# The low part of every third weight block of the input projections, made on GpSimd instead of VectorE

## The chip, the core and the metric

The kernel runs on one core of a Trainium2 chip. A core has engines with instruction queues of their own: TensorE (PE in the profile, with its weight loads as PEld), VectorE (DVE), ScalarE (ACT), GpSimd (POOL) and SyncE (SP), which here issues nearly all the loads. The engines order themselves by semaphores: an instruction waits until a counter has reached a value, and everything behind it in its own queue waits too. The metric is the device time of one execution in microseconds. Before the change it is 666.17 us, the median of three runs (665.82 to 667.12).

## What is computed

One layer of a decoder trunk on 256 tokens of width 1024, in float32. What matters here is the first part, the mixer:

```python
def mixer(u, w_in, conv_w, gate_b, norm_g, w_branch_m, w_branch_a, w_out):
    proj = u @ w_in                      # u 256 x 1024, w_in 1024 x 10760
    ...                                  # q_m, k_m, v_m, o_m, gates, q_a, k_a, v_a, g_m, g_a
    hm = mlstm_chunkwise(heads(q_m), heads(k_m), heads(v_m), i_pre, f_pre)
    ...
    out, lse = dilated_window_attention(q_a, k_a, v_a, window, dilation, slopes)   # three patterns
    ...
    y = jax.nn.sigmoid(g_m) * (h_m @ w_branch_m) + jax.nn.sigmoid(g_a) * (h_a @ w_branch_a)
    return y @ w_out
```

Ahead of it `mod = silu(c) @ ada_w + ada_b` gives shifts, scales and gates (the "ada" weights). Behind it come a router and sixteen experts, which the change does not touch.

## The kernel before

**Blocks.** The weights of the projections come in 52 blocks of 512 rows by 512 columns, 1 MB each, held as 128 partitions x 2048 values. Blocks 0 to 41 (`BLK_IN` is 42) are those of `w_in`, 42 to 51 those of the branch and output projections. Float32 accuracy is had from three passes of a rounded type: a weight block w is split into `hi` (w rounded, made by ScalarE, line 505) and `lo` (w minus hi, made by VectorE, line 722), the activations likewise into `u_hi` and `u_lo`, and TensorE adds up hi·u_hi, hi·u_lo and lo·u_hi (line 1218 or 1226, 48 or 24 matmuls a block).

**Buffers.** `raw` has 4 slots for loaded blocks, `hi` and `lo` have 3 slots each. ScalarE may write `hi` of block b when block b-3 has been used (line 504). VectorE makes `lo` of block b after `hi` of block b (`hi_ready`, line 720). TensorE starts block b when `lo` of block b is there (`lo_ready`, line 1208). In the written order of each engine, `split_hi(b)` and `split_lo(b)` stand at step b-2.

**Loads.** SyncE walks through a fixed list, `STREAM`, of weight blocks and ada blocks. The item n goes into slot n mod 4, so SyncE waits until item n-4 is used up (`used_up`, line 366): for a weight block until its `lo` is made, for an ada block until VectorE has added it up. Between steps 12 and 36 sixteen ada blocks ("w27, ada, w28, ada, w29, ada, w30" at the place of interest) are in the list. VectorE works each off with four instructions of line 741, right behind the `lo` of the same step.

**Side work.** The steps also carry the two mixers, in an order written out by hand. Two of these pieces matter. At step 24 VectorE makes the masks of the attention (`masks`, lines 887 to 895). At steps 28, 31, 34 and 37 comes the score of one head group: TensorE makes it behind the block (lines 1326, 1328), VectorE adds the bias and takes the maximum (`a_max`, lines 963 to 971), ScalarE takes the exponential (`a_exp`, lines 621, 622). In ScalarE's queue `hi` of the next block but two stands behind that exponential: `a_max0` sits behind `lo` of block 30 on VectorE, `a_exp0` waits for it on ScalarE, `hi` of block 31 stands behind `a_exp0`, and `lo` of block 31 waits for that `hi`.

**GpSimd** makes some constants at the start, clears `mod` (line 487), and then waits until the last attention probabilities are made (`a_prob3`, line 489) to write two small tables.

Of the kernel before, what the change touches and what calls it, by code (L numbers as in the profile page):

```python
# [16 lines left out]
ALU = mybir.AluOpType  # L17
ACT = mybir.ActivationFunctionType
F32 = mybir.dt.float32
# [21 lines left out]
RAW, RING = 4, 3  # L41
# [25 lines left out]
NBLK = len(BLOCKS)  # L67
BLK_IN = 2 * len(IN_GROUPS)
AHEAD = RING - 1

# [25 lines left out]
for _s in range(2, NBLK):  # L98
    if _s + AHEAD < NBLK:
        STREAM.append(("w", _s + AHEAD))  # L100
    if _s in ADA_AT:
        STREAM.append(("ada", ADA_AT[_s]))
POS = {item: n for n, item in enumerate(STREAM)}
# [7 lines left out]
def build(nc, A, out):  # L111
    with ExitStack() as ctx:
# [4 lines left out]
        def at(name, kib, shape, dt=F32):  # L117
            return nc.alloc_sbuf_tensor_at(name, shape, dt, offset=base + int(kib * K))
# [12 lines left out]
        def sem(name):  # L131
            return ctx.enter_context(nc.semaphore(name))


        raw = [at(f"raw{i}", 8 * i, [P, KB, NB]) for i in range(RAW)]
        hi = [at(f"hi{i}", 32 + 8 * i, [P, KB, NB], F32R) for i in range(RING)]
        lo = [at(f"lo{i}", 56 + 8 * i, [P, KB, NB], F32R) for i in range(RING)]
# [85 lines left out]
        raw_loaded = [sem(f"raw_loaded{i}") for i in range(RAW)]  # L223
        ada_done, ada_turned = sem("ada_done"), sem("ada_turned")
        hi_ready, lo_ready, block_done = sem("hi_ready"), sem("lo_ready"), sem("block_done")
        evac_act, evac_dve = sem("evac_act"), sem("evac_dve")
        consts_ready, acc_zero = sem("consts_ready"), sem("acc_zero")
        pool_step, act_step, dve_step = sem("pool_step"), sem("act_step"), sem("dve_step")
# [90 lines left out]
        def after(eng, *events):  # L319

            for e in events:
                engine, count = where[e]
                eng.wait_ge(side_sem[engine], count)
# [36 lines left out]
        def raw_here(eng, item):  # L360
# [2 lines left out]
            eng.wait_ge(raw_loaded[n % RAW], 16 * (n // RAW + 1))  # L363
            return raw[n % RAW]

        def used_up(eng, item):

            kind, n = item
            if kind == "w":
                eng.wait_ge(lo_ready, n + 1)  # L370
            elif n in ADA_PE:
                eng.wait_ge(ada_turned, ADA_PE.index(n) + 1)
            else:
                eng.wait_ge(ada_done, ada_count(n))

        def ada_count(a):

            return ADA_DVE.index(a) + 1 if a < ADA_FIRST else a + 1 - len(ADA_PE)
# [20 lines left out]
        def _(sp):  # L399
# [50 lines left out]
            for n in range(2):  # L450
                used_up(sp, STREAM[-1])
                load_chunk(3 + n)
# [20 lines left out]
        @block.gpsimd  # L473
        def _(pool):
            step = stepper(pool, pool_step)
            step(nc.gpsimd.memset(ones[:], 1.0))
            step(nc.gpsimd.memset(neg_tri[:], 0.0))
            nc.gpsimd.affine_select(out=ident[:], in_=neg_tri[:], compare_op=ALU.not_equal, fill=1.0, base=0,
                                    pattern=[[-1, P]], channel_multiplier=1).then_inc(consts_ready, 1)
            nc.gpsimd.affine_select(out=tri_le[:], in_=ones[:], compare_op=ALU.is_ge, fill=0.0, base=0,  # L480
                                    pattern=[[1, P]], channel_multiplier=-1).then_inc(consts_ready, 1)
            pool.wait_ge(consts_ready, 2)
            nc.gpsimd.affine_select(out=neg_tri[:], in_=neg_tri[:], compare_op=ALU.is_ge, fill=NEG, base=0,
                                    pattern=[[1, P]], channel_multiplier=-1).then_inc(consts_ready, 1)

            nc.gpsimd.iota(dist_i, pattern=[[-1, T]], base=P, channel_multiplier=1).then_inc(consts_ready, 1)
            nc.gpsimd.memset(mod[:], 0.0).then_inc(acc_zero, 1)

            after(pool, "a_prob3")
            nc.gpsimd.iota(slot_id, pattern=[[1, SLOTS]], base=0, channel_multiplier=0,  # L490
                           allow_small_or_imprecise_dtypes=True).then_inc(consts_ready, 1)
            nc.gpsimd.affine_select(out=tri_lt, in_=ones[:], compare_op=ALU.is_ge, fill=0.0, base=-1,
                                    pattern=[[1, P]], channel_multiplier=-1).then_inc(consts_ready, 1)
# [3 lines left out]
        def _(act):  # L497
# [41 lines left out]
            for s in range(NBLK):  # L539
                if s + AHEAD < NBLK:  # L540
                    split_hi(s + AHEAD)
                if s == 1:
# [171 lines left out]
        def _(dve):  # L714
# [2 lines left out]
            ramp = rt[:, 15, 0, :]  # L717

            def split_lo(b):
                dve.wait_ge(hi_ready, b + 1)  # L720
                src = raw[POS[("w", b)] % RAW]
                V.tensor_tensor(lo[b % RING][:], src[:], hi[b % RING][:].bitcast(F32), ALU.subtract  # L722
                                ).then_inc(lo_ready, 1)
# [71 lines left out]
            for s in range(NBLK):  # L795
                if s + AHEAD < NBLK and s != 1:
                    split_lo(s + AHEAD)
                if s == 0:
# [232 lines left out]
            n = 0  # L1031
# [123 lines left out]
        def _(pe):  # L1155
# [37 lines left out]
            for s, (g, k0, first, end) in enumerate(BLOCKS):  # L1193
# [11 lines left out]
                if g == 25:  # L1205
                    after(pe, f"y_lo{k0 // KB}")
                x_hi, x_lo = {"bm": (hm_hi, hm_lo), "ba": (ha_hi, ha_lo), "wo": (y_hi, y_lo)}.get(kind, (u_hi, u_lo))
                pe.wait_ge(lo_ready, s + 1)
                w_hi, w_lo = hi[s % RING], lo[s % RING]
                banks = banks_of(g)  # L1210
                if channel_major:
# [312 lines left out]
```

## Time and profile before

| | us |
|---|---|
| median of three runs (lowest, highest) | 666.17 (665.82, 667.12) |
| span of the profiled execution | 663.3 |
| PE busy in the span | 630.7 |
| DVE busy | 332.2 |
| ACT busy | 243.2 |
| POOL busy | 5.6 |

The span runs from the first instruction of the profiled execution to the last, so 2.9 us of the median lie around it. A busy share is an average over the whole span; the projections take the stretch from about 28 us to 385 us, the experts that from 400 us to 650 us. What a change in one stage is worth is read from that stage, and above all from the waits of the engine that never rests there.

### The profile page before, as it was taken

Reading aid. Unit: us, or ns where it says so; the run is one execution under the profiler, and the core shown is the slowest. Engines: PE = TensorE matmul, PEld = TensorE weight load, DVE = VectorE, ACT = ScalarE, POOL = GpSimd, SP = SyncE. Lnnn points to the kernel's source line nnn. Section 1 sums busy time; section 2 is a strip of 40 time slices with the busy share of each in tenths; the row PEclk is TensorE's granted clock in tenths of the full one; section 3 lists DMA queues with packets and bytes.
Section 4 is the critical chain, followed back from the end, with each engine's and each line's share of the span. In section 5 each row is a group of like instructions: output and inputs, shape, how many; then the busy total and the mean of one; then the engine's idle time right before and its main releaser. Section 6 shows DMA issues by size and latency. Waiting matters only on the chain.

```text
span 663.3 us, 9100 instructions
## 1 busy us (share of the span) xinstructions
PE 630.7 (95%) x3817; PEld 465.4 (70%) x3817; DVE 332.2 (50%) x546; ACT 243.2 (37%) x357; POOL 5.6 (1%) x13
## 2 busy tenths in 40 slices
PE   4697999999999999999999999999999999999993
PEld 4697988999998888999998864444453535444440
DVE  3876976857679878684556551112121211111125
ACT  3415647354453476546424552021121302111121
POOL 3000000000000000000000000000000000000000
PEclk9797999999999999999999979999999999999998
DMA  9994553886678964465647796999999999999701
GB/s 316 361 379 159 191 191 127 298 274 224 221 253 271 358 223 172 136 237 191 216 166 254 260 375 229 385 389 400 387 400 387 401 387 401 387 401 387 280 1 65
DMA packets 86313, 184.76 MB, mean 279 GB/s; under 512 B 5401, under 2 KB 5505, under 8 KB 86273
## 3 DMA queue, kind: packets, MB, share of 16 engines
q1 hardware_dynamic: 83746, 184.06, 76.9%
q10 hardware_dynamic: 2528, 0.16, 0.3%
q8 instruction: 27, 0.44, 0.3%
q14 instruction: 12, 0.10, 0.0%
HBM read 183.16 MB, written 1.05 MB: 278 GB/s over the span
## 4 chain that ended last, share of the span: by engine, by line
PE 92%; DVE 4%; DMA 2%; issue 1%; ACT 0%; SPq 0%; DVEq 0%; ACTq 0%
PE ps L1218 30%; PE ps L1226 15%; PE ps L1464 8%; PE ps L1443 8%; PE ps L1444 8%; PE ps L1427 5%; PE ps L1420 5%; PE ps L1454 2%; DMA raw<-in_ada_w_dram 2%; PE ps L1289 1%; PE ps L1328 1%; PE ps L1313 1%; PE ps L1376 1%; PE ps L1275 1%; PE ps L1301 1%
## 5 line engine op out<-in xcount | busy, mean ns | idle before, releaser
L1218 PE MATMUL ps<-u_hi,hi 128*128 128x256 f32 x448 | 131.0, 292 | 9.3 <-DVE u_lo L782 9.3
L722 DVE TENSOR_TENSOR lo<-raw,hi 128x2048 fp32r<-128x2048 f32 x52 | 118.7, 2288 | 35.6 <-ACT hi L505 35.3
L1218 PE MATMUL ps<-u_lo,hi 128*128 128x256 f32 x448 | 128.8, 287 | 0.0
L1218 PE MATMUL ps<-u_hi,lo 128*128 128x256 f32 x448 | 128.7, 287 | 0.0
L505 ACT CAST hi<-raw 128x2048 fp32r<-128x2048 f32 x52 | 98.8, 1908 | 50.0 <-PE ps L1218 24.7
L1443 PE MATMUL ps<-ring,xe_t 128*64 128x512 f32 x256 | 111.6, 594 | 0.0
L1444 PE MATMUL ps<-ring,xe_t 128*64 128x512 f32 x256 | 111.5, 594 | 0.0
L1218 PEld LDWEIGHTS ps<-u_hi,hi 128*128 128x128 f32 x448 | 88.1, 197 | 9.6 <-DVE u_lo L782 9.5
L1218 PEld LDWEIGHTS ps<-u_lo,hi 128*128 128x128 f32 x448 | 88.2, 197 | 0.1
L1218 PEld LDWEIGHTS ps<-u_hi,lo 128*128 128x128 f32 x448 | 87.9, 196 | 0.0
L1106 DVE SCALAR_TENSOR_TENSOR he<-ps,scat,sg 64x512 f32<-64x512 f32 x16 | 12.0, 750 | 115.7 <-ACT sg L689 115.7
L1443 PEld LDWEIGHTS ps<-ring,xe_t 128*64 128x64 f32 x256 | 34.4, 137 | 38.0 <-issue 33.5
L1444 PEld LDWEIGHTS ps<-ring,xe_t 128*64 128x64 f32 x256 | 34.4, 137 | 36.5 <-issue 36.5
L1464 PE MATMUL ps<-ring,he_t 128*64 128x512 f32 x256 | 56.7, 595 | 0.0
L1119 DVE COPY y_e<-ps 64x512 f32<-64x512 f32 x32 | 22.0, 689 | 66.0 <-PE ps L1464 65.8
L689 ACT ACTIVATE sg<-ps 64x512 f32<-64x512 f32 x16 | 9.5, 592 | 110.9 <-PE ps L1444 110.9
L683 ACT ACTIVATE xe_t<-ps,ffn_col 128x128 f32<-128x128 f32 x64 | 24.1, 457 | 67.5 <-PE ps L1420 67.5
L741 DVE SCALAR_TENSOR_TENSOR mod<-raw,cs,mod 128x512 f32<-128x512 f32 x64 | 48.0, 750 | 1.7
L1226 PE MATMUL ps<-hi,u_hi 128*128 128x512 f32 x112 | 44.3, 396 | 0.0
L1226 PE MATMUL ps<-lo,u_hi 128*128 128x512 f32 x112 | 43.7, 390 | 0.0
L1226 PE MATMUL ps<-hi,u_lo 128*128 128x512 f32 x112 | 43.6, 390 | 0.0
L1464 PEld LDWEIGHTS ps<-ring,he_t 128*64 128x64 f32 x256 | 17.7, 137 | 32.5 <-issue 32.0
(282 smaller groups left out, 851.9 us busy)
## 6 DMA issues: line engine op xcount, KB each, us to landing
raw<-in_w_in_dram SPq DMA_DIRECT2D x42, 1024.0 KB, 5.4
ring<-in_w_gate_e_dram SPq DMA_DIRECT2D x32, 1024.0 KB, 12.0
ring<-in_w_up_e_dram SPq DMA_DIRECT2D x32, 1024.0 KB, 14.1
ring<-in_w_down_e_dram SPq DMA_DIRECT2D x32, 1024.0 KB, 14.3
raw<-in_ada_w_dram SPq DMA_DIRECT2D x24, 1024.0 KB, 5.8
raw<-in_w_branch_m_dram SPq DMA_DIRECT2D x4, 1024.0 KB, 5.3
raw<-in_w_out_dram SPq DMA_DIRECT2D x4, 1024.0 KB, 5.5
raw<-in_w_branch_a_dram SPq DMA_DIRECT2D x2, 1024.0 KB, 6.1
```

The costliest lines, as they stand in the source:

```text
L505: nc.scalar.copy(hi[b % RING][:], src[:]).then_inc(hi_ready, 1)
L683: ins = A_(xe_t[:, kk, :], ps[5 + 2 * j][:, k * P:(k + 1) * P], ACT.Identity, scale=ffn_col[:, 1, kk:kk + 1], bias=ffn_col[:, 0, kk:kk + 1])
L722: V.tensor_tensor(lo[b % RING][:], src[:], hi[b % RING][:].bitcast(F32), ALU.subtract).then_inc(lo_ready, 1)
L741: ins = V.scalar_tensor_tensor(out=dst, in0=src[:, k, :], scalar=cs[:, kk:kk + 1], in1=dst, op0=ALU.mult, op1=ALU.add)
L1119: ins = V.tensor_copy(y_e[64 * s:64 * s + 64, h * NB:(h + 1) * NB], ps[7 if s == 0 else 4][64 * h:64 * h + 64, :])
L1218: ins = mm(dst, w[:, k, cols], x[:, k0 + k, :], start=(first and c % 2 == 0 and k == 0 and n == 0), stop=(end and k == KB - 1 and n == 2), ...
L1226: ins = mm(ps[banks[t]][:], x[:, k0 + k, rows_t], w[:, k, :], start=(first and k == 0 and n == 0), stop=(end and k == KB - 1 and n == 2))
L1420: ins = mm(ps[5 + 2 * j][:, k * P:(k + 1) * P], x_hat[:, t, (KB * j + k) * P:(KB * j + k + 1) * P], onehot[:, t, :], start=(t == 0), stop= ...
L1427: ins = mm(ps[2 * t + h][:], scat[side][:, t * P:(t + 1) * P], y_e[:, h * NB:(h + 1) * NB], start=False, stop=False, skip_group_check=True)
L1443: mm(gate, x, w_gate[:, k, :], start=(k == 0), stop=(k == KT - 1))
L1444: ins = mm(up, x, w_up[:, k, :], start=(k == 0), stop=(k == KT - 1))
L1464: ins = mm(ps[7 if s == 0 else 4][64 * h:64 * h + 64, :], he_t[:, s, k, :], w_down[:, k, h * NB:(h + 1) * NB], start=(k == 0), stop=(k == ...
```

## The change

A function `pool_splits(b)` names 14 blocks: 2, 5, 8 and so on to 41. For these VectorE's `split_lo` returns at once, and GpSimd makes `lo` with the same subtraction. It has the 14 instructions in its queue in the order of the blocks, behind the clearing of `mod` and ahead of its wait for `a_prob3`, each with a wait for `hi` of its block. They raise a semaphore of their own, `lo_ready_pool`. TensorE, ahead of a block, and SyncE, ahead of a load into a used slot, wait on the semaphore of the engine that makes that block's `lo`.

```diff
+def pool_splits(b):
+    return b % 3 == 2 and b < BLK_IN
...
+        lo_ready_pool = sem("lo_ready_pool")
...
+        def low_ready(eng, b):
+
+            same = sum(pool_splits(x) == pool_splits(b) for x in range(b + 1))
+            eng.wait_ge(lo_ready_pool if pool_splits(b) else lo_ready, same)
+
         def used_up(eng, item):
 
             kind, n = item
             if kind == "w":
-                eng.wait_ge(lo_ready, n + 1)
+                low_ready(eng, n)
...
             nc.gpsimd.memset(mod[:], 0.0).then_inc(acc_zero, 1)
 
+            def split_lo(b):
+                pool.wait_ge(hi_ready, b + 1)
+                nc.gpsimd.tensor_tensor(lo[b % RING][:], raw[POS[("w", b)] % RAW][:], hi[b % RING][:].bitcast(F32),
+                                        ALU.subtract).then_inc(lo_ready_pool, 1)
+
+            for b in range(BLK_IN):
+                if pool_splits(b):
+                    split_lo(b)
             after(pool, "a_prob3")
...
             def split_lo(b):
+                if pool_splits(b):
+                    return
                 dve.wait_ge(hi_ready, b + 1)
...
-                pe.wait_ge(lo_ready, s + 1)
+                low_ready(pe, s)
```

The engine orders show what stands where. In them `raw_49` to `raw_52` are the four slots of `raw`, `hi_53` to `hi_55` and `lo_56` to `lo_58` the three slots each of `hi` and `lo`. First VectorE before, from the `lo` of block 25 to the `lo` of block 30 and the start of `a_max0`:

```order
L722 TENSOR_TENSOR lo_57<-raw_51,hi_54 128x2048
L741 SCALAR_TENSOR_TENSOR mod<-raw_52,cs,mod 128x512 x4
L722 TENSOR_TENSOR lo_58<-raw_49,hi_55 128x2048
L887 CAST dist<-turned 128x256
...
L722 TENSOR_TENSOR lo_56<-raw_50,hi_53 128x2048
L741 SCALAR_TENSOR_TENSOR mod<-raw_51,cs,mod 128x512 x4
L722 TENSOR_TENSOR lo_57<-raw_52,hi_54 128x2048
L741 SCALAR_TENSOR_TENSOR mod<-raw_49,cs,mod 128x512 x4
L722 TENSOR_TENSOR lo_58<-raw_50,hi_55 128x2048
L741 SCALAR_TENSOR_TENSOR mod<-raw_51,cs,mod 128x512 x4
L722 TENSOR_TENSOR lo_56<-raw_52,hi_53 128x2048
L963 SCALAR_TENSOR_TENSOR bias_a<-dist,masks 128x256
```

The same stretch of VectorE after the change (its lines are numbered 22 higher there):

```order
L744 TENSOR_TENSOR lo_57<-raw_51,hi_54 128x2048
L763 SCALAR_TENSOR_TENSOR mod<-raw_52,cs,mod 128x512 x4
L909 CAST dist<-turned 128x256
...
L744 TENSOR_TENSOR lo_56<-raw_50,hi_53 128x2048
L763 SCALAR_TENSOR_TENSOR mod<-raw_51,cs,mod 128x512 x4
L744 TENSOR_TENSOR lo_57<-raw_52,hi_54 128x2048
L763 SCALAR_TENSOR_TENSOR mod<-raw_49,cs,mod 128x512 x4
L763 SCALAR_TENSOR_TENSOR mod<-raw_51,cs,mod 128x512 x4
L744 TENSOR_TENSOR lo_56<-raw_52,hi_53 128x2048
L985 SCALAR_TENSOR_TENSOR bias_a<-dist,masks 128x256
```

The two `lo_58`, of blocks 26 and 29, are gone from VectorE; all else stands in the order it had. They are in GpSimd's queue, of which this is the part from the clearing of `mod` on, after the change:

```order
L499 MEMSET mod 128x4096
L503 TENSOR_TENSOR lo_58<-raw_49,hi_55 128x2048
L503 TENSOR_TENSOR lo_58<-raw_50,hi_55 128x2048
...
L503 TENSOR_TENSOR lo_58<-raw_50,hi_55 128x2048 x5
L510 IOTA bias_a 128x64
```

There are 14 of them in a row, with nothing else between, all into the same slot of `lo`.

## Rows read from the trace of the kernel before

**Rows 1.** Busy time by stretch: us, each engine's busy time, TensorE's granted clock, DMA.

```profile
core 0: us, PE busy (x) PEld busy (x) DVE busy (x) ACT busy (x) POOL busy (x), PEclk, DMA share, GB/s
0.00:54.00 54.00, 35.01 (x227) 34.79 (x228) 36.37 (x52) 20.54 (x26) 5.20 (x11) 0.88 0.95 334
54.00:385.00 331.00, 331.00 (x2266) 307.22 (x2266) 235.15 (x336) 167.42 (x213) 0.43 (x2) 0.99 0.66 224
195.00:227.00 32.00, 32.00 (x153) 26.92 (x152) 28.85 (x36) 15.81 (x14) 0.00 (x0) 1.00 0.89 308
```

**Rows 2.** Waits of PE: total us, times, longest.

```profile
PE ps L1218 <- DVE u_lo L782: 9.3, 2, 5.3
```

**Rows 3.** Timeline of POOL: start, us, instruction, idle before it.

```profile
0.80 0.21 POOL L476 MEMSET ones<- 128x128 f32 x1 [0.29 <-POOLq L1513]
...
1.74 0.29 POOL L480 TENSOR_SCALAR_AFFINE_SELECT tri_le<-ones 128x128 f32<-128x128 f32 x1
...
2.71 3.51 POOL L487 MEMSET mod<- 128x4096 f32 x1
```

**Rows 4.** Timeline of DVE, from the start of the kernel.

```profile
10.57 1.42 DVE L757 TENSOR_SCALAR x_in<-x_in,st 128x1024 f32<-128x1024 f32 x2
...
26.45 1.22 DVE L782 TENSOR_TENSOR u_lo<-u_f,u_hi 128x1024 fp32r<-128x1024 f32 x1
```

**Rows 5.** Timeline of DVE, lo of blocks 26 to 31 and what stands between.

```profile
199.30 3.11 DVE L741 SCALAR_TENSOR_TENSOR mod<-raw,cs,mod 128x512 f32<-128x512 f32 x4
202.32 2.28 DVE L722 TENSOR_TENSOR lo<-raw,hi 128x2048 fp32r<-128x2048 f32 x1
...
207.83 2.28 DVE L722 TENSOR_TENSOR lo<-raw,hi 128x2048 fp32r<-128x2048 f32 x1
...
213.05 2.28 DVE L722 TENSOR_TENSOR lo<-raw,hi 128x2048 fp32r<-128x2048 f32 x1
...
218.28 2.28 DVE L722 TENSOR_TENSOR lo<-raw,hi 128x2048 fp32r<-128x2048 f32 x1
220.48 3.11 DVE L741 SCALAR_TENSOR_TENSOR mod<-raw,cs,mod 128x512 f32<-128x512 f32 x4
224.37 2.29 DVE L722 TENSOR_TENSOR lo<-raw,hi 128x2048 fp32r<-128x2048 f32 x1 [0.79 <-ACT hi L505]
226.58 0.42 DVE L963 SCALAR_TENSOR_TENSOR bias_a<-dist,masks 128x256 f32<-128x256 f32 x1
...
234.83 2.29 DVE L722 TENSOR_TENSOR lo<-raw,hi 128x2048 fp32r<-128x2048 f32 x1 [0.65 <-ACT hi L505]
```

**Rows 6.** Timeline of ACT, hi of blocks 26, 29 and 30.

```profile
197.92 1.92 ACT L505 CAST hi<-raw 128x2048 fp32r<-128x2048 f32 x1
...
215.31 1.91 ACT L505 CAST hi<-raw 128x2048 fp32r<-128x2048 f32 x1 [4.78 <-DMA raw<-in_w_in_dram]
...
222.43 1.91 ACT L505 CAST hi<-raw 128x2048 fp32r<-128x2048 f32 x1 [2.83 <-DMA raw<-in_w_in_dram]
```

**Rows 7.** Timeline of PE, first matmul of blocks 26 to 31.

```profile
207.43 0.39 PE L1226 MATMUL ps<-hi,u_hi 128*128 128x512 f32 x1
...
212.87 0.39 PE L1226 MATMUL ps<-hi,u_hi 128*128 128x512 f32 x1
...
218.31 0.39 PE L1226 MATMUL ps<-hi,u_hi 128*128 128x512 f32 x1
...
225.53 0.59 PE L1226 MATMUL ps<-hi,u_hi 128*128 128x512 f32 x1
...
231.21 0.39 PE L1226 MATMUL ps<-hi,u_hi 128*128 128x512 f32 x1
...
237.56 0.48 PE L1226 MATMUL ps<-hi,u_hi 128*128 128x512 f32 x1
```

**Rows 8.** Timeline of SP: loads of block 29, then of blocks 30 to 32.

```profile
210.14 0.37 SPq L405 DMA_DIRECT2D raw<-in_w_in_dram  x1
...
215.36 5.59 SPq L405 DMA_DIRECT2D raw<-in_w_in_dram  x3
```

**Rows 9.** Timeline of DVE, lo of blocks 34 and 35.

```profile
255.50 4.49 DVE L722 TENSOR_TENSOR lo<-raw,hi 128x2048 fp32r<-128x2048 f32 x2 [0.65 <-ACT hi L505]
```

**Rows 10.** Timeline of PE, first matmul of block 34.

```profile
258.88 0.36 PE L1218 MATMUL ps<-u_hi,hi 128*128 128x256 f32 x1
```

## The prediction

> **What bounds the kernel now.** I read the stretches first, since the change touches only blocks 2 to 41. From 54 us to 385 us PE is busy for 331.00 us of 331.00, while DVE is busy for 235.15 and POOL for 0.43 [rows 1]. So in the whole stretch in which 13 of the 14 moved instructions lie, TensorE never waits for anybody. Work taken from VectorE there shortens nothing; the change can only leave the time as it is, or make a new wait. The waits of PE say the same: the largest one that VectorE has a part in is for `u_lo`, 9.3 us in two waits, and both lie ahead of 54 us [rows 2]. The first is over before `lo` of block 2 is wanted. The second hangs on TensorE itself, which makes the second half of the modulation only behind block 2. The `lo` of block 2 stands in front of neither.
>
> So the question is which step is close to making TensorE wait, and whether the change moves it. The stretch from 195 to 227 us is where VectorE is densest: 28.85 us busy of 32.00 [rows 1]. There the masks, three ada blocks and the `lo` of blocks 26 to 30 follow each other, and the only idle piece after 199.30 is 0.79 us ahead of `lo` 30 [rows 5]. At its end hangs a chain that leads back to TensorE: `a_max0` on VectorE, starting at 226.58, then `a_exp0` and `hi` 31 on ScalarE, then `lo` 31 at 234.83, which ends at 237.12 [rows 5]. TensorE starts block 31 at 237.56 [rows 7]. **The slack there is 0.44 us**, the smallest that I find from block 3 on. The next chain of this kind ends with `lo` 34, at 255.50 + 2.29 = 257.79, for a start of the block at 258.88 [rows 9, 10]: slack 1.09 us.
>
> **What is removed.** 14 instructions of 2.28 us on VectorE, 31.9 us of its busy time. From the start of one `lo` to that of the next instruction it is 2.20 us (218.28 to 220.48) [rows 5]; that is what the queue gains per block. On the path that sets the end it is worth nothing, since VectorE is not waited for.
>
> **What is added on GpSimd.** The trace has no subtraction on POOL, so the price is bounded. Clearing 4096 values takes 3.51 us and clearing 128 takes 0.21 [rows 3], that is 3.30 / 3968 = 0.83 ns per value written and 0.10 us fixed. Selecting from 128 values takes 0.29 [rows 3]: one input read costs (0.29 - 0.21) / 128 = 0.63 ns more per value. Writing alone is the lower bound: 0.10 + 2048 x 0.83 ns = 1.8 us. With two inputs read it is 0.10 + 2048 x (0.83 + 1.25) ns = 4.4 us; the 0.08 us are read to 0.01, so 4.0 to 4.7. I take **4.5 us**, since that counts all three operands and the others leave some out. As an upper bound I take twice the read cost again, 0.10 + 2048 x (0.83 + 2.50) ns = 6.9 us.
>
> By the Trainium skill, "GPSIMD Engine Reference", section 3.1, an add of two float32 tensors of 2048 values takes 4497 ns on GpSimd and 2293 ns on VectorE. Of the two the trace shows the second, with 2.28 us [rows 5].
>
> **Is POOL itself late?** It has `hi` 26 at 197.92 + 1.92 = 199.84 [rows 6], and the block starts at 207.43 [rows 7]: 7.6 us for one instruction, and that is the tightest of the 14. `lo` 29 has from 217.22 to 225.53, 8.3 us [rows 6, 7]. Even 6.9 us fit when POOL starts at once. The two instructions of a pair are never closer than three blocks, some 17 us, so POOL's queue does not pile up. Its wait for `hi` 41 now stands ahead of its two small tables, which are wanted only by the router, over 80 us later. SyncE waits for a moved `lo` some 2 us longer before it reloads that slot. Behind block 29 that is the load of block 32, the last of the three that start at 215.36 [rows 8]; its `hi` stands behind `hi` 31, which is done only at 234.8, when `lo` 31 starts [rows 5]. It costs nothing.
>
> **Do the two engines run side by side?** This is the term that decides. Before, no instruction of POOL lies beside one of VectorE in the projections [rows 1], so the cost to VectorE is between nothing and one full turn per moved instruction. What the rows do show is how VectorE uses its inputs. Scaling 1024 values with one input takes 0.71 us (1.42 for two), subtracting 1024 with two inputs takes 1.22 us [rows 4]. It reads one input about twice as fast as two, so the two-input form already fills the ways in. The ada instructions and the `lo` are of the two-input form. If POOL reads by one of these ways too, it and such an instruction of VectorE take turns. I take the turns, because POOL's own reading is then to be added to ways that are full.
>
> The Trainium skill states just this, in "SBUF — State Buffer", section "SBUF: two separate sides": a VectorE instruction with two SBUF inputs and a GpSimd instruction that reads SBUF exclude each other for a whole instruction. No row of the kernel before shows it. By that rule the result is the one below; without it, the first rival.
>
> **The sum with turns.** From 199.30 to the start of `a_max0` at 226.58 VectorE loses two `lo` (2 x 2.20) and waits for two turns of POOL (2 x 4.5): +4.6 us. The idle 0.79 us take some of it, since `hi` 30 moves less than VectorE does: `a_max0` starts 3.8 us later. On the way:
> - POOL asks at 199.84, gets its turn behind the first ada instruction at 200.05, and ends `lo` 26 at 204.6, in time for 207.43.
> - `lo` 27 ends at 210.11 + 2.3 = 212.4, in time for 212.87, and `lo` 28 at 215.33 + 2.3 = 217.6, in time for 218.31 [rows 5, 7].
> - The load of block 29 goes out at 210.14 when `lo` 27 has freed its slot, and `hi` 29 starts 5.17 us later, waiting for it [rows 6, 8]. All of this moves by 2.3: `hi` 29 ends at 219.5, POOL's `lo` 29 at 224.2 or so, in time for 225.53.
> - The load of block 30 moves by 2.3 likewise, and `hi` 30 ends at 224.34 + 2.3 = 226.6. VectorE reaches `lo` 30 at 224.37 + 3.8 = 228.2 and ends it at 230.4, in time for 231.21.
> - `lo` 31 ends at 237.12 + 3.8 = 240.9, for a block that would start at 237.56. **TensorE waits 3.4 us.**
>
> Afterwards TensorE and its chains are all shifted alike. The turn of block 32 falls into an idle time of VectorE, and moves `a_max1` by less than 1.09 us. The convolutions read one input from PSUM, and I let them run beside POOL. So the profiled span goes from 663.3 to 666.7, and the median, 2.9 us more, from 666.17 to **669.6 us** (+0.5%).
>
> **The rivals.**
> *Side by side.* If POOL's reading costs VectorE nothing, VectorE gains 4.4 us in the dense stretch, `a_max0` can start when TensorE's score is there, and TensorE, which waits for nothing, goes on as before: 666.2 us, no change. For it: no row shows the opposite. It turns into the case above at a certain price e per moved instruction: 2 x (e - 2.20) must exceed 0.79 + 0.44, so e over 2.8 us. This is the case that is not slower.
> *POOL too slow.* If a subtraction takes 10 us, seven of the 14 `lo` come late, the one of block 26 by 2.4 us and the others by less, some 8 us in all: about 674 us. Against it: the bound of 6.9 us.
> *Faster.* VectorE would have to be waited for in the projections. Only the start has such waits, and there the moved `lo` 2 is not in the chain. At most some tenths of a microsecond from loads that go out sooner: 665.9 us.
> *Not what it says.* The queues show the 14 instructions on GpSimd and gone from VectorE, so this drops out.
>
> **How the numbers follow.** Turns 0.57, side by side 0.35, POOL too slow 0.05, faster 0.03. Faster or slower means by over 0.2%, 1.33 us, about what a measurement of this kernel can tell from no change. In the turns case a price of 3.0 us gives 0.4 us, one of 4.5 gives 3.4, one of 6 gives 6.4; so 0.04 of its chance falls within 0.2%. That makes slower 0.58, same 0.39, faster 0.03. The range must hold both large cases: from 665.6 (side by side, with the spread of the runs) to 672.8 (turns at some 6 us). The likeliest case alone has 667.6 to 672.8.
>
> **What would show each step right or wrong.** In the profile after, POOL has 14 more instructions; their mean gives the price. If the engines take turns, instructions of line 763 (the ada line) grow from 0.78 us (3.11 for four [rows 5]) to up to 5 us where POOL works, or start late, and VectorE's time from the ada instructions behind `lo` 25 to `a_max0` is longer than 27.3 us. TensorE then has a wait for `lo` at block 31, near 237 us, of about 3.4 us, and none elsewhere. If they run side by side, the ada instructions stay at 0.78 us, PE stays busy for 331 us of 331, and `a_max0` starts at about 225.6 us. I am wrong if `lo` on POOL takes over 7.6 us, or if the wait sits at another block than 31.

## The result, and the profile of the changed kernel

The changed kernel takes 669.32 us in the median of 8 runs, the kernel before 666.21 us in the same session. One run of the changed kernel, at 680.38 us, was disturbed: it counts in that median, which is 668.75 us without it, and not in the ratio. The ratio is **1.0048, 95% interval 1.0031 to 1.0065**: slower by about 3.2 us. The profiled execution took 670.06 us, with a span of 668.2 us (before: 663.3).

I read the result in the order of the prediction, the stretches first. From the windows of the changed kernel (columns as in [rows 1]; the third is the stretch of block 31):

```profile
54.00:385.00 331.00, 328.29 (x2249) 304.62 (x2250) 239.08 (x322) 167.24 (x211) 62.47 (x15) 0.99 0.65 223
195.00:227.00 32.00, 32.00 (x155) 27.08 (x154) 29.57 (x34) 14.65 (x14) 9.43 (x2) 1.00 0.72 246
241.00:246.70 5.70, 5.68 (x25) 4.72 (x26) 5.63 (x3) 4.63 (x6) 4.62 (x1) 1.00 0.57 187
```

TensorE (PE), which was busy for 331.00 us of 331 before, is now idle for 331.00 - 328.29 = 2.7 us. GpSimd (POOL) has its new 62 us. And VectorE (DVE) is busier than before, 239.08 us against 235.15 [rows 1], although 13 instructions of 2.28 us have left this stretch. Three groups of instructions show most of it (the list of groups: count, busy us, mean ns, idle before):

```profile
L744 DVE TENSOR_TENSOR lo<-raw,hi 128x2048 fp32r<-128x2048 f32 x38 | 86.9, 2289 | 30.6 <-ACT hi L525 30.3
L763 DVE SCALAR_TENSOR_TENSOR mod<-raw,cs,mod 128x512 f32<-128x512 f32 x64 | 77.6, 1214 | 1.8
...
L503 POOL TENSOR_TENSOR lo<-raw,hi 128x2048 fp32r<-128x2048 f32 x14 | 67.0, 4783 | 237.4 <-ACT hi L525 237.4
```

A `lo` costs POOL 4.78 us in the mean. The 64 ada instructions, the same as before, have gone from a mean of 750 ns to 1214 ns: 29.7 us more busy time with no more work, about what the 13 took with them. The rest of the growth is one instruction of the first mixer, `h_m<-h_m,gm,sig_o` with both tensors in SBUF, which takes 4.86 us at 285.17 beside the `lo` of block 38 where its like take 0.48. Where such time goes is seen in the two timelines. VectorE of the changed kernel (start, us, instruction, number merged in the row, idle before it):

```profile
76.47 2.68 DVE L839 SCALAR_TENSOR_TENSOR qk_m<-ps,vec,qk_m 128x255 f32<-128x255 f32 x6 [1.05 <-ACT qk_m L571]
...
199.96 7.35 DVE L763 SCALAR_TENSOR_TENSOR mod<-raw,cs,mod 128x512 f32<-128x512 f32 x4
...
210.53 2.29 DVE L744 TENSOR_TENSOR lo<-raw,hi 128x2048 fp32r<-128x2048 f32 x1
212.73 3.11 DVE L763 SCALAR_TENSOR_TENSOR mod<-raw,cs,mod 128x512 f32<-128x512 f32 x4
215.76 2.28 DVE L744 TENSOR_TENSOR lo<-raw,hi 128x2048 fp32r<-128x2048 f32 x1
217.96 10.35 DVE L763 SCALAR_TENSOR_TENSOR mod<-raw,cs,mod 128x512 f32<-128x512 f32 x8
228.23 2.28 DVE L744 TENSOR_TENSOR lo<-raw,hi 128x2048 fp32r<-128x2048 f32 x1
230.43 0.42 DVE L985 SCALAR_TENSOR_TENSOR bias_a<-dist,masks 128x256 f32<-128x256 f32 x1
...
238.67 2.29 DVE L744 TENSOR_TENSOR lo<-raw,hi 128x2048 fp32r<-128x2048 f32 x1 [0.64 <-ACT hi L525]
```

and POOL:

```profile
75.72 4.62 POOL L503 TENSOR_TENSOR lo<-raw,hi 128x2048 fp32r<-128x2048 f32 x1 [14.03 <-ACT hi L525]
...
200.57 4.62 POOL L503 TENSOR_TENSOR lo<-raw,hi 128x2048 fp32r<-128x2048 f32 x1 [14.53 <-ACT hi L525]
219.92 4.82 POOL L503 TENSOR_TENSOR lo<-raw,hi 128x2048 fp32r<-128x2048 f32 x1 [14.74 <-ACT hi L525]
```

Four ada instructions take 3.11 us when POOL rests (the row at 212.73), and 7.35 us beside the `lo` of block 26 (the row at 199.96): **one of the four is caught and holds the whole turn of POOL inside its own duration**, 7.35 - 3.11 = 4.24 us more. Eight of them beside the `lo` of block 29 take 10.35 us instead of two times 3.11, again 4.13 more. The profile doesn't show this as a wait; it shows a longer, busy instruction. The row at 76.47 is the counter-case: six convolution instructions take 2.68 us beside POOL's `lo` of block 8 (75.72 to 80.34), no more than anywhere else. They read one input from PSUM.

What TensorE pays (waits of PE: us in total, times, longest):

```profile
PE ps L1240 <- DVE u_lo L804: 9.3, 2, 5.4
PE ps L1248 <- DVE lo L744: 1.7, 1, 1.7
...
PE ps L1323 <- DVE prob L997: 0.6, 1, 0.6
```

and where, in its timeline:

```profile
238.09 1.20 PE L1323 MATMUL ps<-ident,prob 128*128 128x128 f32 x9 [0.63 <-DVE prob L997]
241.02 0.50 PE L1248 MATMUL ps<-hi,u_hi 128*128 128x512 f32 x1 [1.73 <-DVE lo L744]
```

The wait for `u_lo` is what it was [rows 2]. The other two are new, 3 us apart. The first matmul of block 31 starts at 241.02 where it was 237.56 [rows 7]; that of block 30 starts at 231.86 where it was 231.21, so 0.65 us of these 3.46 were there before the two waits, and **2.8 us arise between blocks 30 and 31**. The two waits are 2.4 of them; the other 0.4 show as no wait.

### The profile page after: what moved, and what is told of

Its sections match the earlier page's. It is cut to its first block, busy times and chain, and to the rows that moved or that the text cites. A ratio compares the mean times of both kernels' runs of the same rounds, so it can differ in the third digit from the quotient of the medians.

```text
span 668.2 us, 9100 instructions
## 1 busy us (share of the span) xinstructions
PE 633.6 (95%) x3817; PEld 467.8 (70%) x3817; DVE 339.4 (51%) x532; ACT 243.1 (36%) x357; POOL 72.5 (11%) x27
## 4 chain that ended last, share of the span: by engine, by line
PE 82%; DVE 11%; ACT 2%; DMA 2%; issue 2%; SPq 0%; DVEq 0%; ACTq 0%
PE ps L1240 25%; PE ps L1248 9%; PE ps L1486 8%; PE ps L1465 8%; PE ps L1466 8%; PE ps L1449 5%; PE ps L1442 5%; DVE mod L763 3%; PE ps L1476 2%; DVE lo L744 2%; DVE acc_a L763 1%; DMA raw<-in_ada_w_dram 1%; ACT hi L525 1%; PE ps L1188 1%; PE ps L1311 1%
## 5 line engine op out<-in xcount | busy, mean ns | idle before, releaser
L744 DVE TENSOR_TENSOR lo<-raw,hi 128x2048 fp32r<-128x2048 f32 x38 | 86.9, 2289 | 30.6 <-ACT hi L525 30.3
L503 POOL TENSOR_TENSOR lo<-raw,hi 128x2048 fp32r<-128x2048 f32 x14 | 67.0, 4783 | 237.4 <-ACT hi L525 237.4
L763 DVE SCALAR_TENSOR_TENSOR mod<-raw,cs,mod 128x512 f32<-128x512 f32 x64 | 77.6, 1214 | 1.8
```

The source lines that it names most:

```text
L503: nc.gpsimd.tensor_tensor(lo[b % RING][:], raw[POS[("w", b)] % RAW][:], hi[b % RING][:].bitcast(F32), ALU.subtract).then_inc(lo_ready_pool, 1)
L763: ins = V.scalar_tensor_tensor(out=dst, in0=src[:, k, :], scalar=cs[:, kk:kk + 1], in1=dst, op0=ALU.mult, op1=ALU.add)
```

## The experiments

The profiles differ at their two ends, also where nothing was changed: the stretch behind block 51 is 278.5 us before, 279.9 after, and from 278.6 to 281.5 in the runs below. So for the effect of the change I use a distance in the middle, **from the first matmul of block 10 to that of block 31**. Before it is 237.56 - 98.81 = 138.75 us, after 241.02 - 99.45 = 141.57 us. The medians and ratios are of the whole time, each with its runs of the kernel before on the same chip; a ratio is worked out from all these runs and is not quite the quotient of the two medians. The last column has the waits for VectorE up to block 51 that are longer than before by 0.5 us or more.

| kernel | median, us | before, us | ratio (95% interval) | block 10 to 31, us | new waits of PE, us |
|---|---|---|---|---|---|
| the change | 669.32 | 666.21 | 1.0048 (1.0031 to 1.0065) | +2.82 | `lo` 1.7, `prob` 0.6 |
| only blocks 26 and 29 | 668.36 | 665.46 | 1.0042 (1.0025 to 1.0058) | +2.80 | `lo` 1.7, `prob` 0.6 |
| the other twelve | 666.26 | 665.46 | 1.0013 (1.0 to 1.0027) | 0.0 | `u_lo` 1.0 more (at block 3) |
| only block 26 | 667.49 | 665.46 | 1.0026 (1.0014 to 1.0039) | +1.40 | `lo` 1.1 |
| only block 29 | 667.39 | 665.82 | 1.0013 (0.9999 to 1.0027) | +0.81 | `lo` 0.6 |
| `lo` in four pieces | 668.32 | 666.79 | 1.0034 (1.0018 to 1.005) | +2.0 | `lo` 1.7 |
| masks early | 673.59 | 665.46 | 1.0124 (1.0105 to 1.0143) | +3.44 | `u_lo` 1.0 more (at block 3), `qk_m` 3.0 (at block 10), `lo` 1.6 |
| masks early, `lo` 11 on VectorE | 669.95 | 665.82 | 1.0062 (1.0044 to 1.008) | +1.88 | `qk_m` 0.8, `lo` 1.6 |
| one ada block later | 668.44 | 665.82 | 1.0037 (1.0023 to 1.005) | +0.17 | `u_lo` 1.1 more (at block 3), `lo` 0.7 further on |
| one ada block later, no `lo` moved | 665.76 | 665.82 | 0.9996 (0.9984 to 1.0009) | 0.0 | none |

### Which of the 14 cost the time

The theory says that two turns, at blocks 26 and 29, are late for block 31, and that the other twelve cost nothing. The rival is a cost that is spread: a little for each moved instruction. Two kernels take the change apart.

```diff
 def pool_splits(b):
-    return b % 3 == 2 and b < BLK_IN
+    return b in (26, 29)
```

> GpSimd makes lo of blocks 26 and 29 alone, VectorE that of the other 50. Theory (turns, and only the dense stretch from 199 to 227 us has no room for them): the whole loss is here, 669.0 us or +0.4%, TensorE waits 2 to 3 us at block 31, and one ada instruction is stretched to about 5 us behind each of the two. Rival (the loss is spread over all 14 moved blocks, 0.2 us each): 666.6 us, nothing to be measured.

And the opposite, `b % 3 == 2 and b < BLK_IN and b not in (26, 29)`:

> GpSimd makes the 12 other lo, VectorE those of blocks 26 and 29 as before. Theory (turns without consequence where VectorE has idle time): ada instructions are still stretched to 5 us at blocks 2, 14, 17, 23, 32, 35, but TensorE waits for none of it: 666.2 us, no change. Rival (spread over all 14): about 668.8 us.

With the two alone the two new waits of PE are, to the tenth, those of the full change shown above. Without them both are gone and the distance to block 31 is that of before. The spread cost falls: the ada instructions beside `lo` 32 and `lo` 35 are caught as before, and TensorE is not late for it.

But the twelve are not quite free. Their profile has a longer wait for `u_lo`, 10.3 us instead of 9.3 [rows 2], and the 1.0 us lies ahead of block 3:

```profile
PE ps L1240 <- DVE u_lo L804: 10.3, 2, 5.3
```

VectorE in the kernel before, and then with the twelve:

```profile
49.69 0.17 DVE L769 TENSOR_TENSOR chan<-ps,vec 128x8 f32<-128x8 f32 x1 [3.46 <-PE ps L1175]
```

```profile
30.76 9.77 DVE L763 SCALAR_TENSOR_TENSOR acc_a<-raw,cs,acc_a 128x512 f32<-128x512 f32 x7
...
47.57 2.29 DVE L744 TENSOR_TENSOR lo<-raw,hi 128x2048 fp32r<-128x2048 f32 x1 [1.06 <-ACT hi L525]
49.78 0.16 DVE L791 TENSOR_TENSOR chan<-ps,vec 128x8 f32<-128x8 f32 x1
```

POOL's `lo` of block 2 catches an ada instruction of the row at 30.76. The load of block 3 waits for the slot of that ada block and goes out at 40.57 instead of 35.87, `lo` 3 starts at 47.57 instead of 43.94, and `chan`, from which `u_lo` is made, now stands right behind it, where VectorE had 3.46 us to spare before. Whether TensorE feels it differs from profile to profile. Of the six kernels with `lo` 2 on POOL three wait for `u_lo` 1.0 to 1.1 us longer than before; the changed kernel and the one with pieces don't (9.3), and one waits 0.2 longer. In the changed kernel TensorE comes to block 2 at 43.62, in the kernel with the twelve at 41.98. The ratio of the twelve leaves room for up to 1.8 us, so a cost of this size is neither excluded nor shown by the time.

In the profile of the two alone something else is to be seen, in the window of block 31:

```profile
241.00:248.20 7.20, 7.17 (x26) 5.82 (x27) 6.65 (x6) 4.67 (x7) 0.00 (x0) 0.80 0.87 292
```

The block takes from 241.03 to 248.14, 7.1 us, at a granted clock of 0.80; in the changed kernel the same block, with the same wait ahead of it, took 5.7 us at 1.00. A part of the block ran at the lower level of 1.2 GHz (0.5), the rest at 2.4 (1.0); PE had stood idle for 1.7 us just ahead of it. So the same wait can cost 1.4 us more in one execution than in another. This profile's own time is 671.29 us, the highest of its seven runs.

### One turn or two

My sum took 0.79 us of idle time off the two turns together. Only the `lo` of block 26, and only that of block 29, show where this idle time is:

> GpSimd makes lo of block 26 alone. Theory by the formula of the prediction with the measured price (an instruction caught in a turn takes 4.99 us for 0.75, so +4.24 - 2.20 = +2.0 us for VectorE, of which 0.79 idle and 0.44 slack take 1.23): TensorE waits 0.8 us, 667.0 us. Rival (the stall comes with any moved lo in the stretch, as one late load of block 29): the same +3 us as with both. Second rival (the two only hurt together by another way): nothing, 666.2 us.

> GpSimd makes lo of block 29 alone. Its turn falls behind lo 28, so it cannot hold back the load of block 30, and the 0.79 us that VectorE is idle ahead of lo 30 are there to be used. Theory: VectorE +2.0 us, less 0.79, less 0.44: TensorE waits 0.8 us or somewhat less at block 31, 667.0 us, while block 26 alone gave 1.1 us since its turn moved the load as well. Rival (the place of the turn makes no difference): 1.1 us again, 667.5.

Only block 26, VectorE, and its `hi` of block 30 on ScalarE:

```profile
223.28 3.10 DVE L763 SCALAR_TENSOR_TENSOR mod<-raw,cs,mod 128x512 f32<-128x512 f32 x4
226.91 2.29 DVE L744 TENSOR_TENSOR lo<-raw,hi 128x2048 fp32r<-128x2048 f32 x1 [0.52 <-ACT hi L525]
```

```profile
224.97 1.90 ACT L525 CAST hi<-raw 128x2048 fp32r<-128x2048 f32 x1 [4.01 <-DMA raw<-in_w_in_dram]
```

Only block 29, the same two places:

```profile
215.97 10.36 DVE L763 SCALAR_TENSOR_TENSOR mod<-raw,cs,mod 128x512 f32<-128x512 f32 x8
226.25 2.29 DVE L744 TENSOR_TENSOR lo<-raw,hi 128x2048 fp32r<-128x2048 f32 x1
```

```profile
223.14 1.91 ACT L525 CAST hi<-raw 128x2048 fp32r<-128x2048 f32 x1 [2.84 <-DMA raw<-in_w_in_dram]
```

With the turn at block 26 VectorE is free at 226.39 and still waits for `hi` 30, which ends at 226.87: its load waited for `lo` 28, and that was late by the turn. The idle time moves along and absorbs only a part, 0.27 of 0.79 us, and block 31 is late by 1.40 us. With the turn at block 29 the `lo` of block 28 is early (213.77), `hi` 30 is done at 225.05, and VectorE goes from the ada instructions straight to `lo` 30. The idle time is used up, and block 31 is late by 0.81 us only. So the same extra time on VectorE costs less behind `lo` 28 than ahead of it. The times lie in that order too, with ratios of 1.0026 and 1.0013, but their intervals overlap. The expectation for the single turn at block 26 missed: it counted the idle time as used. That for block 29 held in the profile, 0.6 us of wait.

### Is it that POOL reads

The disputed cost can be had by itself. To the kernel before, with all `lo` on VectorE, ten instructions on POOL were added that write 2048 values per partition to a buffer that is free then, each behind the `hi` of blocks 2 to 11: a clearing, a copy of one input, a subtraction of two inputs. Both inputs are the same small tile `ones`, read over and over. Nothing is left out of the computation. The three differ in one line.

```diff
+            for n, b in enumerate(JUNK_AT):
+                pool.wait_ge(hi_ready, b + 1)
+                if n:
+                    pool.wait_ge(junk_made, n)
+                nc.gpsimd.memset(junk_out, 0.0).then_inc(junk_made, 1)
```

> The kernel before, and beside it GpSimd clears an unused tile of 2048 values as soon as hi of each of the blocks 2 to 11 is there, which is when VectorE starts lo. GpSimd reads nothing here. It leaves the result as it is. If only reading excludes: lo on VectorE stays at 2.29 us and the clearing at 1.8 us. If any work of GpSimd on SBUF excludes: lo is recorded with up to 4.1 us, or the clearing with up to 4.

> As the run with the clearing, but GpSimd copies 2048 values: one input read, one output written. Price by the rows of the selecting: about 3.1 us. If reading excludes: lo on VectorE is caught for up to 3 us and recorded with up to 5.4, at those blocks where the copy is first. If it takes two inputs to exclude: lo stays at 2.29 us.

> As the run with the copy, but GpSimd subtracts with two inputs read, 2048 values, as the change does: about 4.6 us. Both theories expect lo on VectorE to be caught, recorded with up to 6.9 us, or GpSimd's instruction to be prolonged by 2.3 us where lo is first. The convolution's instructions (one input in PSUM) stay at 0.48 us. This run is the yardstick for the other two.

Clearing (groups of instructions):

```profile
L497 POOL MEMSET h_m<- 128x2048 f32 x10 | 18.1, 1809 | 69.4 <-ACT hi L516 69.2
...
L733 DVE TENSOR_TENSOR lo<-raw,hi 128x2048 fp32r<-128x2048 f32 x52 | 118.7, 2289 | 35.6 <-ACT hi L516 35.3
```

Copying (groups; the timeline of POOL; all instructions of the ada line, min/median/max ns):

```profile
L497 POOL COPY h_m<-ones 128x2048 f32<-128x2048 f32 x10 | 23.5, 2349 | 65.3 <-ACT hi L516 65.2
...
L733 DVE TENSOR_TENSOR lo<-raw,hi 128x2048 fp32r<-128x2048 f32 x52 | 124.7, 2404 | 33.0 <-ACT hi L516 32.6
```

```profile
65.32 1.90 POOL L497 COPY h_m<-ones 128x2048 f32<-128x2048 f32 x1 [2.74 <-ACT hi L516]
```

```profile
L752 DVE SCALAR_TENSOR_TENSOR acc_a<-raw,cs,acc_a x24: 750/752/2270, 12.7 to 45.8; 128x512 f32<-128x512 f32 x24
```

Subtracting:

```profile
L497 POOL TENSOR_TENSOR h_m<-ones 128x2048 f32<-128x2048 f32 x10 | 51.7, 5175 | 45.0 <-ACT hi L516 44.0
```

```profile
L752 DVE SCALAR_TENSOR_TENSOR acc_a<-raw,cs,acc_a x24: 750/752/3972, 12.6 to 47.4; 128x512 f32<-128x512 f32 x24
```

When POOL only writes, no instruction of VectorE is longer: 52 `lo` of 2289 ns. As soon as POOL reads, even one input, VectorE's two-input instructions are caught: an ada instruction of 0.75 us takes up to 2.27 us beside a copy and up to 3.97 beside a subtraction, and where VectorE was first it is POOL's that grows (the copies of 1.90 us alone have a mean of 2.35). The copy was expected at 3.1 us and the subtraction at 4.6; both are cheaper.

The times of these three, one run each, are 665.04, 667.88 and 670.43 us. In the last TensorE waits for an ada sum behind block 2,

```profile
PE ps L1187 <- DVE acc_a L752: 3.1, 1, 3.1
```

and block 10 starts at 102.91 instead of 98.81, while from there to block 31 all three take what the kernel before takes.

The rule in the Trainium skill, "SBUF — State Buffer", section "Who interferes with whom", says the same in two halves: a VectorE instruction with two SBUF inputs contends with a GpSimd instruction that reads SBUF, and not with one that only writes. By that rule, the trace agrees: 0.75 us beside the clearing, 2.27 and 3.97 beside the other two.

### Would shorter turns help

Each of POOL's `lo` was cut into four instructions of 512 values, so that VectorE can get in between:

```diff
-                nc.gpsimd.tensor_tensor(lo[b % RING][:], raw[POS[("w", b)] % RAW][:], hi[b % RING][:].bitcast(F32),
-                                        ALU.subtract).then_inc(lo_ready_pool, 1)
+                for k in range(KB):
+                    ins = nc.gpsimd.tensor_tensor(lo[b % RING][:, k, :], raw[POS[("w", b)] % RAW][:, k, :],
+                                                  hi[b % RING][:, k, :].bitcast(F32), ALU.subtract)
+                ins.then_inc(lo_ready_pool, 1)
```

> As the changed kernel, but each lo of GpSimd is made in 4 instructions of 512 values. Theory (a turn is as long as one instruction, and VectorE gets its own between two of them): no ada instruction is longer than about 2 us (1.2 + 0.75), four of them are stretched per block and not one, the sum per block is the same 4 to 5 us, GpSimd takes some 7 us for a lo: the time is within 1 us of 669.3. Rival (the loss comes from the length of one turn): with turns of 1.2 us the loss goes to a quarter, 667.0 us.

POOL's groups of this kernel:

```profile
L504 POOL TENSOR_TENSOR lo<-raw,hi 128x512 fp32r<-128x512 f32 x56 | 82.8, 1509 | 221.2 <-ACT hi L527 221.2
```

and two rows of VectorE:

```profile
205.17 1.38 DVE L911 CAST dist<-turned 128x256 f32<-128x256 int32 x1
...
217.96 9.89 DVE L765 SCALAR_TENSOR_TENSOR mod<-raw,cs,mod 128x512 f32<-128x512 f32 x8
```

A `lo` now takes 4 x 1.51 = 6.0 us instead of 4.78, since four pieces cost more than one instruction even undisturbed (1.26 to 1.30 us each, 5.1 to 5.2 for four) and each waits for its own turn. No ada instruction is longer than 1.8 us, but more of them are caught: eight take 9.89 us beside the `lo` of block 29 instead of 6.22, so VectorE loses 3.7 us there instead of 4.1, and 3.9 instead of 4.2 at block 26. The wait for `lo` stays at 1.7 us and that for `prob` is gone; block 31 is late by 2.0 us instead of 2.8. The rival, which had the loss go to a quarter, falls: the length of one turn is not the main thing, the sum of the turns is.

### Two repairs, and what they hit

If the dense stretch of VectorE is what makes the turns late, taking work out of it should give the time back. The masks (3.3 us on VectorE, 207.22 to 210.53) stand behind the first ada block there. First they were moved to another place of the order:

```diff
-MASKS_AT = 24
+MASKS_AT = 8
```

> The changed kernel with the masks made at step 8 and not at step 24, which takes 3.3 us of VectorE out of the dense stretch and leaves all 14 lo on GpSimd. Theory (what runs out is VectorE's time between 199 and 227 us): both turns are still there, but a_max0 starts in time and TensorE's wait of 1.7 us at block 31 is gone: 666.4 us. Rival (GpSimd's own lateness, or the loads that wait for its lo): nothing of that has changed, the time stays at 669.3 us.

It is the slowest kernel of all, 8.1 us over before. Its waits of PE:

```profile
PE ps L1248 <- DVE qk_m L839: 3.0, 1, 3.0
PE ps L1248 <- DVE lo L744: 1.6, 1, 1.6
```

and VectorE's timeline:

```profile
92.78 4.61 DVE L913 TENSOR_SCALAR turned<-turned 128x256 int32<-128x256 int32 x1
...
204.56 7.34 DVE L763 SCALAR_TENSOR_TENSOR mod<-raw,cs,mod 128x512 f32<-128x512 f32 x4
211.83 2.28 DVE L744 TENSOR_TENSOR lo<-raw,hi 128x2048 fp32r<-128x2048 f32 x1
...
218.97 2.29 DVE L744 TENSOR_TENSOR lo<-raw,hi 128x2048 fp32r<-128x2048 f32 x1 [1.84 <-ACT hi L525]
```

Two things happened. At the new place POOL's `lo` of block 11 works (92.63 to 97.23), and a mask instruction of 0.29 us, with one input in SBUF, was caught for 4.61 us; the convolutions behind it came late, and TensorE waited 3.0 us for them and then ran block 10 in 7.2 us instead of 5.6, at a mean granted clock of 0.77. That is a new kind of victim. And at block 31 only a third was won. The wait for `lo` is 1.6 us instead of 1.7 and that for `prob` is gone, so block 31 is late by 1.85 us instead of 2.82 (of the +3.44 in the table the other 1.6 are block 10 itself). Yet VectorE had gained what it should: block 26 starts 4.6 us later than in the changed kernel (212.70 against 208.09), `lo` 27 only 1.3 us later (211.83 against 210.53), so it is 3.3 us ahead. **The expectation fell**, and ScalarE and a further row of VectorE say why:

```profile
217.03 1.91 ACT L525 CAST hi<-raw 128x2048 fp32r<-128x2048 f32 x1 [3.04 <-DMA raw<-in_w_in_dram]
```

```profile
225.14 6.82 DVE L763 SCALAR_TENSOR_TENSOR mod<-raw,cs,mod 128x512 f32<-128x512 f32 x4 [0.85 <-DMA raw<-in_ada_w_dram]
```

The load of block 28 needs the slot of the ada block whose instruction was caught, so it goes out at 211.94 only, `hi` 28 starts at 217.03, and `lo` 28 waits 1.84 us for it; the second ada block behind it waits 0.85 us more for its own load. So 2.7 of the 3.3 us are lost again. **There is a second chain through the ring of loads, close behind VectorE's queue**: in the changed kernel `hi` 28 is done at 214.42, 1.3 us before VectorE comes to `lo` 28 at 215.76. Taking work from VectorE alone shortens the whole by 1.0 us and not by 3.3.

With the `lo` of block 11 given back to VectorE the first of the two should go and the second stay:

> The masks at step 8, and lo of block 11 back on VectorE, so that no turn of GpSimd meets the masks; the 13 other lo on GpSimd. Theory: the wait of 3.0 us for the convolution at block 10 in the run with the early masks came from the mask instruction that was caught for 4.6 us, and goes, with the slow block behind it; the wait of 1.6 us at block 31, which hangs on the loads, stays. About 668 us against 673.6. Rival (the masks at this place cost TensorE 3 us by their own 3.3 us of work): still over 671 us.

It did: 4.1 us over before instead of 8.1, with `qk_m` 0.8 and `lo` 1.6 left. Block 31 is late by 1.88 us, as with the early masks and all 14. The 0.8 that remains at block 10 has no caught instruction in it; I put it down to the masks' own 3.3 us of work at that place, which was not tried by itself.

The second repair moves one of the ada blocks behind the dense stretch, so that both chains are relieved:

```diff
-ADA_AT = {s: ADA_FIRST + i for i, s in enumerate([12, 13, 14, 15, 17, 18, 19, 21, 22, 23, 25, 26, 27, 30, 33, 36])}
+ADA_AT = {s: ADA_FIRST + i for i, s in enumerate([12, 13, 14, 15, 17, 18, 19, 21, 22, 25, 26, 27, 30, 33, 34, 36])}
```

> The changed kernel with one ada block less between lo 25 and lo 28: the ada block of step 23 and those behind it move one place on in the list of loads and in VectorE's queue, and the last but one goes to step 34. All 14 lo stay on GpSimd. This takes 3.1 us of VectorE out of the dense stretch and also the ada instruction, caught in GpSimd's turn, for which the load of block 28 waited. Theory now (two chains run to block 31, VectorE's queue and the ring of loads, and the early masks relieved only the first): both are relieved, TensorE has no wait at block 31, 666.4 us. Rival (it is GpSimd's own lateness or a wait that I have not seen): 669 us.

> The kernel before with the same shift of the ada blocks, all lo on VectorE: the control for the run with the shift in the changed kernel. TensorE waits for nobody between 54 and 385 us before, so both theories expect no change, 666.2 us. If it is faster by itself, the shift hides the cost of the turns and does not remove it.

VectorE's timeline, and the new wait of PE:

```profile
200.68 4.72 DVE L913 TENSOR_SCALAR turned<-turned 128x256 int32<-128x256 int32 x1
...
215.19 10.54 DVE L763 SCALAR_TENSOR_TENSOR mod<-raw,cs,mod 128x512 f32<-128x512 f32 x8
```

```profile
PE ps L1240 <- DVE lo L744: 0.7, 1, 0.7
```

Block 31 is repaired: 138.92 us from block 10 instead of 141.57, without a wait. Both turns still happen, and once more one of them catches a mask instruction. **The expectation for the time fell too**, since the work that was moved lacks room further on: between blocks 31 and 51 this kernel loses 1.0 us (142.55 us against 141.54 before), 0.7 of it in the wait shown. The median is 2.6 us over before. In the profile 0.2 + 1.0 of it are found behind block 10, and 1.1 in the longer wait for `u_lo` ahead of block 3 (10.4 us instead of 9.3), the one that the twelve have too. That would leave 0.3; but the profiled execution, 669.92 us, was the slowest of its twelve runs, so **it is open how much of the 2.6 us each of them has in the median execution**. The same order with all `lo` on VectorE is as fast as before (0.9996), so the order alone costs nothing; what costs is the order together with the turns.

No kernel here is faster than the one before. That fits the first reading: TensorE had nothing to wait for.

## Why the prediction was right, and where it was off

**The bound** (TensorE never waits from 54 to 385 us, so the change can only add) held. No variant is measurably faster than before.

**The engines take turns** held, and was the term that decided. A caught ada instruction takes 0.75 + 4.24 = 5.0 us, and the kernel with the two turns alone shows the whole loss at block 31 while the twelve others show none there. That convolutions with an input from PSUM run beside POOL held as well.

**The price on POOL**, 4.5 us, measured 4.62 alone and 4.78 in the mean, inside its bounds. Its derivation was wrong all the same: I read 0.63 ns per value for each input. The runs show 1.81 us for clearing, 1.90 for copying, 3.8 to 4.0 for subtracting a tensor from itself, and 4.62 for the real subtraction. One input costs 0.09 us, the second some 2 us more. The selection from which I took the read cost is dearer than a plain read; why was not tried. The Trainium skill's 4497 ns ("GPSIMD Engine Reference", section 3.1) would have been as near.

**The times on the way** were hit: `lo` 30 starts at 228.23 (228.2), `a_max0` at 230.43 (230.4), `lo` 31 ends at 240.96 (240.9), `lo` 26 at 205.2 (204.6), `lo` 29 at 224.7 (224.2). But the profiled execution was already 0.65 us later at block 30, for reasons ahead of the stretch, so part of this is luck: against TensorE `a_max0` is late by 3.2 us and not by the forecast 3.8. **TensorE waits 3.4 us** was the mis-sized step; it is 1.7 + 0.6 in waits and 2.8 in the start of block 31. The term behind it is the two turns, taken as POOL's whole price, 2 x 4.5. What VectorE loses to them is 4.24 and 4.13 us, and with these the prediction's own sum comes out: 4.24 + 4.13 - 4.40 - 0.79 - 0.44 = 2.7 us.

**None elsewhere** missed: TensorE also waits 0.6 us for `a_prob0`, at its turning of the probabilities ahead of block 31. It hangs on the same `a_max0`, so the cause is the predicted one, in two portions. At the start the prediction looked for `lo` 2 itself in front of the two `u_lo`. It stands in front of neither, but its turn holds a load back, and three of the profiles wait 1.0 to 1.1 us more for it; the changed kernel's doesn't.

**The idle 0.79 us take some of it** held for both turns together: VectorE goes straight to `lo` 30 at 228.23, and `hi` 30, which I moved by 2.3 us, moved by 2.5 (224.92 against 222.43), or 1.8 against TensorE. The single turns show that the second turn used this idle time; one ahead of `lo` 28 alone has only 0.27 of it.

**The loads** were thought through only for the loads of blocks 29, 30 and 32. The one that came to matter is the load of block 28: it goes out at 207.33 instead of 202.43, since it waits for the slot of the caught ada block. In the changed kernel its chain is 1.3 us ahead of VectorE's queue; in the kernel with early masks VectorE waits for it.

**The span** was forecast with 666.7 us and is 668.2. In every run the span is 1.7 to 1.9 us shorter than the time and not 2.9, so the profiled execution of the kernel before, with 663.3, was one of about 665.1 us, faster than its median. Of the 4.9 us between the two spans 2.8 are the shift of block 31; 0.65 lie ahead of block 10 and 1.4 behind block 51.

**The time**, 669.6 us forecast, 669.32 measured (668.75 over the seven runs of the ratio), is nearer than the steps are, and that is luck: 0.6 us too much for the turns stand against some tenths from elsewhere. Of the 3.1 us between the medians 2.8 are the shift of block 31.

Open: why profiles of these kernels differ by up to 3 us behind block 51, where the granted clock between 385 and 405 us is 0.71 to 0.83 in them, and how often an execution keeps the lower clock behind a wait, as block 31 did in one of the seven profiles with a wait ahead of it. Open too is how often the turn at block 2 costs its 1 us. None of this was tried.

## What to carry to other kernels

Before work goes from VectorE to GpSimd, look at what VectorE does beside it: if those instructions read two inputs from SBUF, the engines take turns, and VectorE loses 4.24 us for the 2.20 it gained. VectorE's queue is then longer, not shorter, and the profile hides it in durations, not in waits: compare the mean duration of an unchanged instruction before and after. And where an instruction is caught, follow the buffer that it frees as well as its queue, since the loads behind that buffer can be the later chain.

## What was not expected of the hardware

- Reading one input costs POOL next to nothing (1.90 us against 1.81 for 2048 values), and it is enough to catch VectorE.
- A mask instruction with one SBUF input, 0.29 us, was caught for 4.61 and 4.72 us. In the run with pieces a cast with one SBUF input took 1.38 us instead of 0.29. VectorE's waits are thus not limited to two-input instructions.
- POOL's instruction grows too when it comes second: 4.62 us alone, up to 5.08 beside ada instructions, 5.18 in the mean for the added subtractions, of 3.8 to 4.0 us alone, where VectorE's `lo` were first.
- After the same 1.7 us wait, block 31 ran in 5.7 us at a granted clock of 1.00 in one profile and in 7.1 us at 0.80 in another.
